# Four small experts beside the large one in place of three, and a loop of two regular jobs in place of three

## What was changed

The group takes the large expert and four small ones, 210 slots in place of 168. `behind` places the small slots in runs of 3 and 6 in place of mostly 1, 3 and 5. The loop has two regular jobs; the expert of rank 3 (the fourth largest) now gets 64 rows in the group in place of 128 in the loop, and up to four extra jobs may run where tokens exceed the rows. Row numbers, the places of the helper steps in the group and the row offsets of the results follow from that.

```diff
-EXTRA = 3
+EXTRA = 4
-COL_RANK = [NE - 1, 0, 0, 4, 5, 6, 1, 2, 3]
-COL_BIG, COL_SMALL, COL_LOOP = 1, 3, 6
+COL_RANK = [NE - 1, 0, 0, 3, 4, 5, 6, 1, 2]
+COL_BIG, COL_SMALL, COL_LOOP = 1, 3, 7
 NCOL = len(COL_RANK) + EXTRA
 SMALL = 64
-NSMALL = 3
-LOOP_MIN, LOOP_MAX = 4, 4 + EXTRA
+NSMALL = 4
+NOTHER = NE - 2 - NSMALL
+LOOP_MIN, LOOP_MAX = 1 + NOTHER, 1 + NOTHER + EXTRA
 G_SLOTS = (1 + NSMALL) * JOB_SLOTS
...
     for ch in range(NCH):
-        behind = [3, 1 if ch == 0 else 3, 1, 5, 3, 3] if ch < NCH - 1 else [3, 3, 6, 6, 0, 2]
+        behind = [3, 1 if ch == 0 else 3, 6, 6, 3, 3] if ch < NCH - 1 else [6, 6, 6, 6, 0, 2]
         for (kind, half), n in zip([("w1", 0), ("w1", 1), ("w3", 0), ("w3", 1), ("w2", 0), ("w2", 1)], behind):
             slots.append(("B", kind, ch, half))
             slots += small[:n]
...
-PLACES_C = 16
+PLACES_C = 22
...
-GROUP_PE = steps_at(*[(s_at(c), ("sT", c)) for c in CS], *[(s_at(NCH * j - 1), ("rows", j)) for j in (1, 2)],
-                    *[(b_at(ch), ("bT", ch)) for ch in BS], *[(sum_at(j) + 3, ("sum", j)) for j in range(2)],
+GROUP_PE = steps_at(*[(s_at(c), ("sT", c)) for c in CS], *[(s_at(NCH * j - 1), ("rows", j)) for j in range(1, NSMALL)],
+                    *[(b_at(ch), ("bT", ch)) for ch in BS], *[(sum_at(j) + 3, ("sum", j)) for j in range(NSMALL - 1)],
...
-        gsel = y_moe[:].rearrange("p t d -> p (t d)")[:, 0:5 * TT * P].rearrange("p (j t n) -> p j t n", j=5, t=TT)
+        gsel = y_moe[:].rearrange("p t d -> p (t d)")[:, 0:(2 + NSMALL) * TT * P].rearrange(
+            "p (j t n) -> p j t n", j=2 + NSMALL, t=TT)
```

More of the change, by code:

```diff
@@ L180, in sum_at @@
     return AT["S", "w2", NCH * j + NCH - 1, 1]
-PLACES_C = 16
+PLACES_C = 22
 CS, BS = range(NSMALL * NCH), range(NCH)
-GROUP_PE = steps_at(*[(s_at(c), ("sT", c)) for c in CS], *[(s_at(NCH * j - 1), ("rows", j)) for j in (1, 2)],
-                    *[(b_at(ch), ("bT", ch)) for ch in BS], *[(sum_at(j) + 3, ("sum", j)) for j in range(2)],
+GROUP_PE = steps_at(*[(s_at(c), ("sT", c)) for c in CS], *[(s_at(NCH * j - 1), ("rows", j)) for j in range(1, NSMALL)],
+                    *[(b_at(ch), ("bT", ch)) for ch in BS], *[(sum_at(j) + 3, ("sum", j)) for j in range(NSMALL - 1)],
                     (s_at(PLACES_C), ("places", 0)), (AT["B", "w2", NCH - 1, 1], ("next", 0)),
-                    (sum_at(2), ("sum", 2)))
+                    (sum_at(NSMALL - 1), ("sum", NSMALL - 1)))
 GROUP_ACT = steps_at((2, ("y0", 0)),
                      *[(AT["S", "w1", c, 1] + 2, ("s1", c)) for c in CS], *[(AT["S", "w3", c, 1] + 2, ("s3", c)) for c in CS],
-                     *[(s_at(c) + 2, ("silu", c)) for c in CS], *[(s_at(NCH * j - 1) + 2, ("rows", j)) for j in (1, 2)],
+                     *[(s_at(c) + 2, ("silu", c)) for c in CS], *[(s_at(NCH * j - 1) + 2, ("rows", j)) for j in range(1, NSMALL)],
                      *[(s_at(c) + 3, ("hi", c)) for c in CS],
                      *[(AT["B", "w1", ch, 1] + 2, ("bsilu", ch)) for ch in BS], *[(b_at(ch) + 2, ("bhi", ch)) for ch in BS],
-                     *[(sum_at(j) + 2, ("raw", j)) for j in range(2)], *[(sum_at(j) + 5, ("sum", j)) for j in range(2)],
-                     (G_SLOTS, ("next", 0)), (G_SLOTS, ("raw", 2)))
-GROUP_DVE = steps_at(*[(s_at(c) + 2, ("act", c)) for c in CS], *[(s_at(NCH * j - 1) + 2, ("rows", j)) for j in (1, 2)],
+                     *[(sum_at(j) + 2, ("raw", j)) for j in range(NSMALL - 1)],
+                     *[(sum_at(j) + 5, ("sum", j)) for j in range(NSMALL - 1)],
+                     (G_SLOTS, ("next", 0)), (G_SLOTS, ("raw", NSMALL - 1)))
+GROUP_DVE = steps_at(*[(s_at(c) + 2, ("act", c)) for c in CS], *[(s_at(NCH * j - 1) + 2, ("rows", j)) for j in range(1, NSMALL)],
                      *[(s_at(c) + 3, ("lo", c)) for c in CS],
@@ L518, in build @@
         posj, mskj, gatej = (m(n, [P, TT, NCOL + 1]) for n in ("posj", "mskj", "gatej"))
-        pose, gate, gmsk = (m(n, [P, TT, NE]) for n in ("pose", "gate", "gmsk"))
+        pose, gate = (m(n, [P, TT, NE]) for n in ("pose", "gate"))
+        gmsk = drow
         selT = m("selT", [P, TT, P])
         cnts, over, ranki, rank, far = (m(n, [P, NE]) for n in ("cnts", "over", "ranki", "rank", "far"))
-        key, place, cap, few, base, step1, step4, step7 = (m(n, [P, NE]) for n in (
-            "key", "place", "cap", "few", "base", "step1", "step4", "step7"))
+        key, place, cap, few, base, step1, step_few, step7 = (m(n, [P, NE]) for n in (
+            "key", "place", "cap", "few", "base", "step1", "step_few", "step7"))
         shift = m("shift", [P, NCOL])
@@ L826, in _ @@
                     serve_blocks(l, ("post_mix", "post_ffn")[i])
-            cleared = [(k * P, P) for k in [0] + list(range(COL_LOOP + 3, NCOL + 1))]
-            cleared += [((COL_SMALL + j + 1) * P + SMALL, P - SMALL) for j in range(2)]
+            cleared = [(k * P, P) for k in [0] + list(range(COL_LOOP + NOTHER, NCOL + 1))]
+            cleared += [((COL_SMALL + j + 1) * P + SMALL, P - SMALL) for j in range(NSMALL - 1)]
             pool.wait_ge(y_zero, 1)
@@ L846, in _ @@
             nc.gpsimd.drain().then_inc(y_free, 1)
-            for j in range(2):
+            for j in range(NSMALL - 1):
                 row = (COL_SMALL + j + 1) * P
@@ L872, in _ @@
                 nc.gpsimd.tensor_tensor(tick[:], neghalf[:, 0:1], neghalf[:, 0:1], ALU.mult).then_inc(y_free, 1)
-            pool.wait_ge(g_kept, 16 * (2 + TT))
+            pool.wait_ge(g_kept, 16 * (NSMALL - 1 + TT))
             pool.wait_ge(rows_ready, 1)
@@ L1692, in back_rows @@
             def back_rows():
-                nc.vector.tensor_scalar(step1[:], place[:], 1.0, 5.0 * P, ALU.is_ge, ALU.mult)
-                nc.vector.tensor_scalar(step4[:], place[:], 4.0, -6.0 * P, ALU.is_ge, ALU.mult)
-                nc.vector.tensor_scalar(step7[:], place[:], 7.0, -6.0 * P, ALU.is_ge, ALU.mult)
+                nc.vector.tensor_scalar(step1[:], place[:], 1.0, 6.0 * P, ALU.is_ge, ALU.mult)
+                nc.vector.tensor_scalar(step_few[:], place[:], 3.0, -6.0 * P, ALU.is_ge, ALU.mult)
+                nc.vector.tensor_scalar(step7[:], place[:], 7.0, -7.0 * P, ALU.is_ge, ALU.mult)
                 nc.vector.scalar_tensor_tensor(out=base[:], in0=place[:], scalar=float(P), in1=base[:],
@@ L1700, in back_rows @@
                 nc.vector.drain()
-                nc.vector.tensor_tensor(step4[:], step4[:], step7[:], ALU.add)
+                nc.vector.tensor_tensor(step_few[:], step_few[:], step7[:], ALU.add)
                 nc.vector.tensor_tensor(base[:], base[:], step1[:], ALU.add)
                 nc.vector.drain()
-                nc.vector.tensor_tensor(base[:], base[:], step4[:], ALU.add)
+                nc.vector.tensor_tensor(base[:], base[:], step_few[:], ALU.add)
                 nc.vector.drain()
```

## What the kernel has to compute

```python
def moe_swiglu(h, w_router, w1, w3, w2):
    logits = (xt @ w_router).astype(jnp.float32)
    top_logits, top_idx = lax.top_k(logits, TOP_K)          # TOP_K = 2, N_EXPERTS = 8
    gates = jax.nn.softmax(top_logits, axis=-1)
    ...
    def expert_block(args):
        x_blk, e = args
        return swiglu(x_blk, w1[e], w3[e], w2[e])           # (silu(x @ w1) * (x @ w3)) @ w2
    ...
    y = jax.ops.segment_sum(yb * gate_buf[:, None], tok_buf, num_segments=n)
```

## The kernel as it stood

| | before |
|---|---|
| time, median of 3 (us) | 1801.97 (1798.7 to 1804.3) |
| profiled execution: time / span (us) | 1791.78 / 1790.1 |
| PE busy (share of the span) | 1686.4 us (94%) |
| DVE busy | 1400.4 us (78%) |
| ACT busy | 1011.1 us (56%) |
| DMA, mean over the span | 503.62 MB, 281 GB/s |
| weight slots of the experts | 336 x 1024 KB |

### Profiler output for the unedited kernel

The page is one execution under the profiler, slowest core; times in us unless marked ns, Lnnn a source line. Parts: engine busy times, 40 slices in busy tenths (PEclk is TensorE's granted clock), DMA queues, the critical chain, the costliest instruction groups (busy, mean ns, idle before and its releaser), DMA issues.

```text
span 1790.1 us, 23711 instructions
## 1 busy us (share of the span) xinstructions
PE 1686.4 (94%) x8929; PEld 1396.9 (78%) x8929; DVE 1400.4 (78%) x1439; ACT 1011.1 (56%) x953; POOL 65.5 (4%) x85
## 2 busy tenths in 40 slices
PE   5999979999999898999999999999999899999996
PEld 5988869999898877778777777776777688788875
DVE  4887777888788765997688777877887788888877
ACT  1544533333454445675666666666666667767664
POOL 1000100000100011000000000000000010010120
PEclk9998999999999898999999999999999999999999
DMA  9455657888545564997898898988899899999993
GB/s 309 151 174 158 232 165 232 271 285 272 189 158 171 188 213 166 357 356 269 314 338 322 296 333 314 341 319 313 326 327 348 298 367 375 360 378 362 359 390 154
DMA packets 270282, 503.62 MB, mean 281 GB/s; under 512 B 12630, under 2 KB 113256, under 8 KB 270184
## 3 DMA queue, kind: packets, MB, share of 16 engines
q1 hardware_dynamic: 262736, 489.72, 78.0%
q0 software_dynamic: 3056, 11.01, 1.8%
q10 hardware_dynamic: 4392, 1.57, 0.4%
HBM read 493.36 MB, written 8.91 MB: 281 GB/s over the span
## 4 chain that ended last, share of the span: by engine, by line
issue 42%; PE 40%; DVE 9%; ACT 4%; POOL 2%; DVEq 1%; ACTq 1%; POOLq 1%; DMA 0%
PE ps L1883 10%; PE ps L1885 9%; PE ps L1884 9%; DVE lo_ring L1789 5%; PE ps L2212 4%; PE ps L2211 4%; DVE lo_ring L1535 2%; ACT stage_hi L1151 2%; PE ps L2338 2%; ACT stage_hi L1085 1%; DVE xn L1824 1%; POOL rstd L814 1%; PE ps L2175 1%; POOL y_back L878 0%; POOL rstd L805 0%
## 5 line engine op out<-in xcount | busy, mean ns | idle before, releaser
L1789 DVE TENSOR_TENSOR lo_ring<-weight_ring,stage_hi 128x2048 fp32r<-128x2048 f32 x168 | 379.1, 2288 | 88.8 <-ACT stage_hi L1151 88.3
L1535 DVE TENSOR_TENSOR lo_ring<-weight_ring,stage_hi 128x2048 fp32r<-128x2048 f32 x168 | 378.2, 2288 | 61.7 <-ACT stage_hi L1085 61.1
L1085 ACT CAST stage_hi<-weight_ring 128x2048 fp32r<-128x2048 f32 x168 | 314.2, 1912 | 61.8 <-DMA weight_ring<-in_moe_w_dram 56.6
L1151 ACT CAST stage_hi<-weight_ring 128x2048 fp32r<-128x2048 f32 x168 | 314.4, 1911 | 5.7 <-DMA weight_ring<-in_moe_w_dram 5.7
L1883 PE MATMUL ps<-h_hi,stage_hi 128*128 128x256 f32 x800 | 233.2, 292 | 8.1 <-DVE h_lo L1248 6.3
L1883 PE MATMUL ps<-stage_hi,xe_hi 128*128 128x512 f32 x560 | 227.3, 406 | 10.2 <-DVE lo_ring L1535 8.8
L1285 DVE TENSOR_TENSOR lo_ring<-weight_ring,stage_hi 128x2048 fp32r<-128x2048 f32 x81 | 184.9, 2292 | 64.7 <-ACT stage_hi L950 57.3
L1884 PE MATMUL ps<-h_lo,stage_hi 128*128 128x256 f32 x800 | 229.6, 287 | 0.0
L1885 PE MATMUL ps<-h_hi,lo_ring 128*128 128x256 f32 x800 | 229.4, 287 | 0.0
L1884 PE MATMUL ps<-lo_ring,xe_hi 128*128 128x512 f32 x560 | 221.3, 395 | 0.0
L1885 PE MATMUL ps<-stage_hi,xe_lo 128*128 128x512 f32 x560 | 221.2, 395 | 0.0
(11 more groups left out here) (379 smaller groups left out, 2565.5 us busy)
## 6 DMA issues: line engine op xcount, KB each, us to landing
weight_ring<-in_moe_w_dram SPq DMA_DIRECT2D x336, 1024.0 KB, 6.9
weight_ring<-in_w_mod_dram SPq DMA_DIRECT2D x48, 1024.0 KB, 6.1
weight_ring<-in_w_in_dram SPq DMA_DIRECT2D x36, 1024.0 KB, 5.5
weight_ring<-in_ffn_w_dram SPq DMA_DIRECT2D x33, 1024.0 KB, 5.7
weight_ring<-in_w_out_dram SPq DMA_DIRECT2D x12, 1024.0 KB, 5.0
moe_rows<-y_moe POOLq DMA_DIRECT2D x5, 512.0 KB, 4.8
moe_rows<-y_e POOLq DMA_DIRECT2D x4, 512.0 KB, 8.2
x_tok<-in_x_dram SPq DMA_DIRECT2D x1, 1024.0 KB, 10.9
```

Source lines behind the costliest of these rows:

```text
L1085: nc.scalar.copy(jst_hi[i % JSTAGES][:], ring[:, n % RING, :]).then_inc(hi_ready, 1)
L1151: nc.scalar.copy(jst_hi[g % JSTAGES][:], ring[:, n % RING, :]).then_inc(hi_ready, 1)
L1535: nc.vector.tensor_tensor(ring_lo[:, n % RING, :], ring[:, n % RING, :], raw(jst_hi[i % JSTAGES][:]), ALU.subtract).then_inc(lo_ready, 1)
L1789: nc.vector.tensor_tensor(ring_lo[:, n % RING, :], ring[:, n % RING, :], raw(jst_hi[g % JSTAGES][:]), ALU.subtract).then_inc(lo_ready, 1)
```

## On the chip

New time over old: 0.9962, so close to no change.

The changed kernel takes 1796.07 us (median of 9 runs, 1788.51 to 1797.62) against 1801.49 us before (median of 9 runs, 1798.7 to 1804.3): a ratio of 0.9962, interval 0.9949 to 0.9975. That is 5.4 us less, where about 30 were forecast; it lies near the upper end of the range of 1740 to 1800 us, which is wide enough to hold it although the sum missed by 24 us.

The account below looks back on a forecast made before the run. The prediction took PE's work to bound the group and transfers the loop: -123.7 us for a loop job, +90 us of matmuls, +4 us of waits, about -30 us, from 1802 to 1772 us, range 1740 to 1800 us.

Parts of the forecast that it names:

- the sum: Whole kernel: -123.7 us for the loop job, +90 us of matmuls, +4 us of waits, about -30 us.
- no extra job runs: Loop: if the fourth largest expert exceeds 64 tokens, an extra job runs, about 1896 us; strongest way to slower (0.24 overall).
- The loop job: Loop: one job of 42 slots, 2.95 us each, is removed, saving 123.7 us.
- the loop's limit: Loop: transfers bound it, at share 1.00 and 367 GB/s, 2.86 us for a slot of 1 MB.
- the transfers had slack: Group: DMA share is 0.90; 168 slots need 480 of 556 us, and 210 slots would need 600 us.
- TensorE's work for one more expert: Group: 336 matmuls, 56 for transposes, some 18 for rows and sums, 410 at 0.220 us each, 90 us.
- a drained ring of weights: Group: in longer runs of small slots PE empties the weight ring faster than transfers fill it, 4 us of new waits.
- 40 us of recorded waits: Group before: PE's recorded waits for weights are only about 40 us, taken as support that PE's work sets it.
- PE's own work sets the group: Group: PE is busy 505.6 of 521 us, so its work, not the transfers, was said to set the length.
- the 646 us that the prediction gave it: Group after the change: forecast at about 646 us, above the 600 us that 210 slots need from the transfers.
- The other way out that the prediction named: Group keeps 3.31 us a slot: 42 slots add 139 us, time 1817 us; called less likely (slower 0.24 overall).

Follow-up runs that it names:

- run 6: Not a label: words of "a run 6 us above that median", the traced run of the kernel before with ScalarE's w1 copy one slot later, 1798.48 us.

## Review

### Why the prediction was wrong

The main cause: in the group the fourth small expert costs almost what its job in the loop had cost. The group grew by 119.8 us (558.2 to 678.0) and the loop shrank by 120.7 us (372.8 to 252.1), so nearly nothing is left of the move; the medians show 5.4 us. The prediction had priced the expert in the group at 94 us, 90 us of TensorE's work and 4 us of waits, and that price is the step that failed: the work was 103 us and the waits 17 us.

- **What was right.** The change takes one loop job away, no extra job runs, and the time falls. The loop job was forecast at 123.7 us and the loop lost 120.7 us. Transfers were called the loop's limit, but TensorE was busy for 123.1 of those 123.7 us, and in the changed kernel a loop job took 124.8 us at a transfer share of 0.96, with TensorE busy for 124.2 us. In the group the transfers had slack, as said: with half of each small slot's bytes left out the group took 675.6 us in place of 678.0, with the transfer share down from 0.91 to 0.62. That the time lies inside the forecast range is owed to the width of the range, not to the sum.

- **TensorE's work for one more expert was sized too low: 90 us forecast, 103 us measured** (busy 535.7 to 638.4 us). I counted 410 matmuls of the program at a mean of 0.220 us for each record of the trace; 484 records were added. The folds of a small chunk (its transposes) are 8 matmuls in the program but 16 records in the trace, 1.9 us a chunk, and the gathers of the rows are 16 in the program and 32 in the trace. The mean also mixes: inside a slot the matmuls of 512 columns follow each other every 0.232 us, and the short helper matmuls pull the mean down. 336 at 0.232 us are 78 us, and 7 chunks at 1.9 us are 13 us: 91 us. Rows and sums add some 6 us by their lengths in the trace, and a stretch of 7.6 us at a granted clock of 0.55, where the kernel before ran at 1.00, some 3 us by my estimate; the last 3 us are not accounted for.

- **The new waits were sized too low, and their mechanism was wrong: 4 us forecast for a drained ring of weights, 17 us measured** (idle time in the group 22.5 to 39.6 us). With half of each small slot's bytes left out TensorE waited for weights just as often and as long (29 times, 30.2 us against 30.8), so it was not waiting for transfers. (The forecast's 40 us of recorded waits before were 27.5 us of weight loads and 12.6 us of matmuls, which overlap; TensorE stood idle for only 15.4 us of the 521 us they were read from.) ScalarE stands in its fixed order waiting for TensorE's w1 product (3.22 us in one stretch of the trace) and casts the weights of the next slots only after it; VectorE follows, and TensorE waits at the end of the circle. With that copy moved one slot later the group fell from 678.0 to 664.4 us and the time from 1796.1 to 1783.4 us, and TensorE's waits for the low part from 30.8 to 23.3 us; what makes the waits that are left stays open. The same move in the kernel before took 1.8 us off its group in one trace (558.2 to 556.4 us) and 9.2 us off its median. The Trainium skill, page "Trainium Architecture — The Big Picture", section "What this means for kernel authors", says that the engines are independent and that work on one holds up work on another only where a semaphore ties them. The traces agree: ScalarE stood idle for those 3.22 us until TensorE's slot had ended, on such a tie.

- **"PE's own work sets the group" was the step that carried the sum, and it holds only down to a second limit close behind.** With 448 of the small experts' matmuls, the products with the low part of w1 and w3, left out (104 us at 0.232 us each) the group still took 663.1 us, above the 646 us that the prediction gave it with all of the work. With half of the small slots' bytes left out as well it took 655.4 us. So the group of 678 us is TensorE's work plus waits. When TensorE had 104 us less to do, its granted clock fell to 0.94 and its waits for the low part of the weights grew to over 70 us; as the transfers were not the reason, I put these waits down to the same circle of ScalarE, VectorE and TensorE, which no run changed in that kernel. A sum of matmul times alone does not give the length of this group.

- **The other way out that the prediction named** (the group keeps its 3.31 us a slot, 139 us for the expert) was a little nearer to the measured 119.8 us than the 94 us of the sum: 678.0 us for 210 slots is 3.23 us a slot, against 3.32 before (558.2 us for 168).

- **Whether the longer runs of small slots cost anything is not settled.** With runs of 4, 4, 4, 6, 2, 4 in place of 3, 3, 6, 6, 3, 3 the time rose to 1809.4 us: the waits for weights fell by 10.5 us, and 11.4 us of waits for VectorE's product took their place, which that order brought with it.

What stays open: the two traces put the change's worth at about 1 us and the medians at 5.4 us; a single trace does not resolve such a difference. In the kernel before the later copy lowered the median by 9.2 us, more than the 1.8 us of its group; the one trace, of a run 6 us above that median, does not show where.

### What to carry to other kernels

Where several engines hand work to each other in a fixed order, a busy share of 94%, as TensorE's in this group, need not mean that the engine's own work alone sets the time: take some of that work away, in an experiment, and see what the next limit is before pricing a gain by the work saved. Price an added piece by all the instruction records that a like piece has in the trace, helpers included, and by the spacing inside a slot, not by the mean over a stretch. And look, in the timeline, for an engine that idles for the consumer of its own output: moving one of its steps can pay (13.6 us of 678 here) though nothing is made faster.

### What the runs showed of the hardware

Taking work away from TensorE gave part of it back through the clock. With 448 of the small experts' matmuls left out the granted clock in the group fell from 0.99 to 0.94 of full speed, and the small experts' products with the low part of w2, which both kernels have, took longer: in the changed kernel

```profile
L2216 PE MATMUL ps<-lo_ring,sa 128*64 128x512 f32 x224 | 87.5, 394 | 0.0
```

and with less to do

```profile
L2216 PE MATMUL ps<-lo_ring,sa 128*64 128x512 f32 x224 | 100.0, 449 | 0.0
```

394 ns became 449 ns in the mean, behind waits for these weights of up to 2.9 us, where the longest had been 1.6 us. The timeline of the kernel with less to do shows one such place:

```profile
1214.11 0.80 PE L2215 MATMUL ps<-stage_hi,sa 128*128 128x512 f32 x1 [2.34 <-DVE lo_ring L1793]
1214.70 0.63 PE L2216 MATMUL ps<-lo_ring,sa 128*64 128x512 f32 x1
1215.13 0.63 PE L2215 MATMUL ps<-stage_hi,sa 128*128 128x512 f32 x1
```

Behind an idle time of 2.34 us the matmuls follow each other every 0.43 us in place of 0.23, and the granted clock of these 3.2 us is 0.51, the lower of its two levels (1.2 in place of 2.4 GHz). A wait does not always do this: behind one of 1.60 us the changed kernel ran for 7.6 us at 0.55, and behind the same wait, of 1.58 us, the kernel before went on at 1.00. Of 104 us taken away, busy time fell by 69 us.
